# Fourth quarter of the first key unit behind the last turned latents, and the constants' wait at the score range

## The edit

The first stage now does all four quarters of the first key unit. The first three stay ahead of the last transposes of the latents, the fourth comes behind them. The second stage's list of quarters begins one later; the signal that the first unit is complete is given by the first quarter of the second unit, and the split of the next weights, which hung on the fourth quarter, is put at the start of the script. VectorE waits for the constants inside `score_range`, before the reductions, and no longer at the start of the block.

```diff
-EARLY_PARTS = 3
+EARLY_PARTS = 4
...
         if b >= BATCHES:
             if b == BATCHES + 1:
-                steps += [("early", part) for part in range(EARLY_PARTS)]
+                steps += [("early", part) for part in range(EARLY_PARTS - 1)]
             steps.append(("latT", b - 3))
+            if b == BATCHES + 1:
+                steps.append(("early", EARLY_PARTS - 1))
...
+    assert EARLY_PARTS == PARTS
+    script.append(("split", split_at[0]))
     put(KEYS_AWAY)
...
-        if part == PARTS - 1:
+        if part == PARTS - 1 or (u, part) == (1, 0):
+
             ins.then_inc(prod_done, 1)
...
         chain(nc.vector.memset(ones[:], 1.0))
-        dve.wait_ge(const_in, 32)
...
             e = ext[:, g, :]
             dve.wait_ge(added, after_group[g])
+            dve.wait_ge(const_in, 32)
             for side, op in ((0, ALU.min), (1, ALU.max)):
```

## What the kernel has to compute

```python
h = rmsnorm(x, g_norm)
proj = jnp.einsum('btd,de->bte', h, w_in)
(q_a, ckv, q_i, k_i, w_i, g_a, q_b, k_b, v_b, g_b, q_c, k_c, v_c, g_c) = jnp.split(proj, _SPLIT_AT, axis=-1)
ckv = rmsnorm(ckv, kv_norm_g)
...
rel = jax.nn.relu(jnp.einsum('bqhd,bsd->bqhs', qi, k_idx).astype(jnp.float32) * D_IDX ** -0.5)
score = jnp.einsum('bqh,bqhs->bqs', wi.astype(jnp.float32) * H_IDX ** -0.5, rel)
score = jnp.where(admissible[None], score, -jnp.inf)
_, idx = lax.top_k(score, k_sel)
...
z = jnp.einsum('bqhd,bshd->bhqs', qb, k).astype(jnp.float32) * D_HEAD ** -0.5
```

## The kernel as it stood

| | |
|---|---|
| time, median of 3 runs | 659.27 us (659.2 to 659.43) |
| profiled execution, its own time | 662.63 us |
| its span, slowest core (core 1) | 660.8 us |
| spans of the other cores | 649.8 to 654.4 us |
| TensorE, matmuls | 625.2 us busy (95%) |
| TensorE, weight loads | 550.9 us busy (83%) |
| VectorE | 420.9 us (64%) |
| ScalarE | 341.8 us (52%) |
| GpSimd | 107.3 us (16%) |
| mean granted clock, core 1 and the others | 0.991, and 0.994 to 0.998 |

### Its profile

One profiled execution on the slowest core, in us unless ns is written; L12 is line 12 of the kernel. 1 busy time (PEld: TensorE's weight loads), 2 busy tenths in 40 slices (PEclk: granted clock), 3 DMA queues, 4 the chain that ended last, 5 costly groups with the idle time before them and its releaser, 6 DMA issues. The chain is left out here.

```text
span 660.8 us, 11672 instructions; the slowest of 8 cores (649.8 to 660.8 us)
## 1 busy us (share of the span) xinstructions
PE 625.2 (95%) x4455; PEld 550.9 (83%) x4455; DVE 420.9 (64%) x719; ACT 341.8 (52%) x659; POOL 107.3 (16%) x94
## 2 busy tenths in 40 slices
PE   9998999999979999999999999999867989999995
PEld 4897999998978989997888888888756879888774
DVE  4666665468627544999999956776826435434624
ACT  3655566478646543244443125666447756566621
POOL 0151232100012101012005423020032511000000
PEclk9999999999999999999999999999979999999998
DMA  8999797655442341232104979799801210001801
GB/s 216 251 243 276 205 276 185 176 135 171 119 121 68 115 131 53 83 111 95 61 11 110 202 175 183 153 207 274 211 23 33 97 33 2 1 2 33 287 1 64
DMA packets 80697, 85.79 MB, mean 130 GB/s; under 512 B 9105, under 2 KB 70097, under 8 KB 79490
## 3 DMA queue, kind: packets, MB, share of 16 engines
q1 hardware_dynamic: 78226, 78.13, 45.1%
q0 software_dynamic: 2416, 6.91, 3.3%
HBM read 61.47 MB, written 18.30 MB: 121 GB/s over the span
## 5 line engine op out<-in xcount | busy, mean ns | idle before, releaser
L134 PE MATMUL ps<-h_hi,key_weights 128*128 128x416 f32 (+1 forms) x320 | 86.1, 350 | 2.4 <-PEq L300 1.9
L1163 PE MATMUL ps<-key_weights,h_hi 128*128 128x512 f32 (+1 forms) x272 | 85.2, 394 | 0.2 <-DVE m_stage L1391 0.2
L551 PE MATMUL ps<-h_hi 128*128 128x256 f32 (+1 forms) x240 | 69.6, 290 | 3.9 <-ACT p_stage L677 2.2
L551 PE MATMUL ps<-h_lo,h_hi 128*128 128x256 f32 (+1 forms) x240 | 68.2, 284 | 0.0
L551 PE MATMUL ps<-h_hi,h_lo 128*128 128x256 f32 (+1 forms) x240 | 67.4, 281 | 0.0
L134 PEld LDWEIGHTS ps<-h_hi,key_weights 128*128 128x128 f32 x320 | 58.7, 188 | 3.1 <-issue 2.9
L1163 PEld LDWEIGHTS ps<-key_weights,h_hi 128*128 128x128 f32 (+1 forms) x272 | 49.4, 182 | 13.4 <-issue 0.7
L1344 DVE TENSOR_SCALAR_CACHE_REDUCE plain_ki<-plain_first_keys,m_small 128x2064 f16<-128x2064 f32 x24 | 56.5, 2355 | 0.0
L134 PE MATMUL ps<-h_lo,key_weights 128*128 128x416 f32 (+1 forms) x160 | 55.9, 349 | 0.0
L1278 ACT ACTIVATE plain_qi<-m_row,m_small 128x1040 uint8<-128x1040 f32 x24 | 27.9, 1164 | 52.1 <-DVE m_small L1335 43.9
L1800 DVE TENSOR_TENSOR_SCAN m_rem<-m_rem,key_raw 128x1024 f32<-128x1024 f32 x16 | 36.7, 2292 | 28.5 <-ACT m_rem L1750 28.5
(11 more groups left out here) (276 smaller groups left out, 1431.2 us busy)
## 6 DMA issues: line engine op xcount, KB each, us to landing
p_xt<-in_x SPq DMA_DIRECT2D x16, 512.0 KB, 7.2
plain_h_hi<-in_w_own SPq DMA_DIRECT2D x15, 512.0 KB, 6.5
plain_h_lo<-in_w_own SPq DMA_DIRECT2D x15, 512.0 KB, 6.9
s_k_c<-m_stage SPq DMA_DIRECT2D x32, 208.0 KB, 2.3
h_hi<-s_k_c SPq DMA_DIRECT2D x8, 516.0 KB, 15.7
key_raw<-in_w_key SPq DMA_DIRECT2D x8, 512.0 KB, 4.6
plain_h_lo<-in_w_out SPq DMA_DIRECT2D x8, 512.0 KB, 4.4
plain_h_lo<-plain_h_lo SPq DMA_DIRECT2D x16, 224.0 KB, 2.7
```

The costliest lines, as they stand in the source:

```text
L134: ins = nc.tensor.matmul(bank[:, 0:c1 - c0], w, h, start=k == 0 and j == 0, stop=k == KT - 1 and j == 2, skip_group_check=True)
L551: ins = nc.tensor.matmul(out, w, h, start=k == 0 and j == 0, stop=k == KT - 1 and j == 2)
L1163: ins = nc.tensor.matmul(out, h, w, start=k == 0 and j == 0, stop=k == KT - 1 and j == 2, skip_group_check=True)
```

## Measured

The kernel needs nearly the same time, 0.3% more.

The changed kernel is slower by 0.3%: the ratio to the kernel before is 1.003, with a 95% interval of 1.0017 to 1.0043. That is about 2 us, where a gain of 2.6 us had been forecast. The median is 660.63 us over 20 runs, beside 659.3 us before, and the profiled execution took 660.43 us.

The account below looks back on a forecast made before the run. TensorE was taken to bound the kernel behind the seam; 1.1 us from the moved quarter plus 1.5 us from the constants gave 2.6 us, so 659.3 - 2.6 = 656.7 us, range 653.8 to 660.0 us.

Parts of the forecast that it names:

- TensorE bounds the kernel there: Behind the seam TensorE is busy 98.65 of 99 us, so idle time removed ahead of that stretch should reach the end.
- six products fit behind the last latent transposes: At the seam, six products taking 1.17 us fit into TensorE's 1.94 us of idle and hold nobody up.
- the forecast gain of 1.5 us: Without VectorE's wait for the constants, 1.5 us of the 1.68 us it holds TensorE at 196.48 is gained.
- that unit isn't earlier, but everything behind it is, by about 1.1 us: Second stage, one quarter fewer: the first score unit keeps its time, everything behind it comes about 1.1 us earlier.
- The strongest way to a slower kernel: From 440 to 480, reordered loads cost the last core some 4 us, its clock drops: about 662 us; chance of slower 0.10.

## Afterwards

### Why the prediction was wrong

The main cause: ScalarE reads its work in order, and the change moved its split of key weights (the copy that makes their high part) ahead of the relu of the second score unit, while the transfer that the split needs takes 4.4 to 5.0 us. ScalarE stood for 3.0 to 3.6 us, and with it, through relu and weighted sum, TensorE for 2.7 to 3.3 us on every core. With the splits alone put back in their old place among the score units, the stretch from the last latent transposes to the first value product fell from 119.8 to 116.7 us (mean of four cores at full clock), and the ratio to the kernel before from 1.003 (1.0017 to 1.0043) to 0.9981 (0.9955 to 1.0007), two intervals that don't overlap. With that split alone moved one quarter earlier in the kernel before, the stretch grew from 119.0 to 120.3 us, and the ratio was 1.0032 (1.0005 to 1.006).

That the later instructions stand behind a waiting one is what the Trainium skill says on the page "PSUM — Partial Sum Buffer", section "Engine vs sequencer instructions": the queues of ScalarE, VectorE and GpSimd are strictly first in, first out. The trace agrees: the second unit's scores were complete at about 194, and their relu ran at 197.59, right behind the split.

Point by point:

- That TensorE bounds the kernel there, so that idle time ahead of the value products and the search rounds counts, was right: in each kernel that was measured, a wait added or removed showed in the length of the stretch.
- That six products fit behind the last latent transposes at no cost was right. The idle time at the seam, where the second stage begins, fell from 1.94 to 0.85 us, and the next stage began 2.2 us after those transposes, as before.
- That VectorE's wait for the constants could go was right, but the forecast gain of 1.5 us was core 1's price. On the eight cores it had held TensorE for 0.5 to 1.8 us, mean 1.2 us with the short wait behind it. Moved alone, it shortened the stretch by 1.3 us.
- The step that failed is "that unit isn't earlier, but everything behind it is, by about 1.1 us", where the unit is the first score unit. It took every instruction behind the first score unit as moved by the same amount. The quarters moved by one place against the score units, and what hangs on quarters moved with them: the second unit's split went ahead of two relus. The weights did not become earlier by that much, since their transfer starts only when the first split is through, its low part on GpSimd included (issued at 192.43 before and 191.60 after, on time axes that differ by 0.83 us at the latent transposes, so at the same moment). The forecast counted what was removed and never asked what ScalarE's next instruction would be.
- The strongest way to a slower kernel was sought 250 us later, where the loads of the attention stages meet and the clock might drop. The main loss was not there: from the last value product to the first product at the end of stick-breaking the mean was 73.9 us before and 74.2 us after. But it is not ruled out for the rest. From that product to the end it was 175.1 and 175.9 us in the profiled executions, and around the wait ahead of it the clock fell on five cores after the change and on one before.

The stall costs twice. Behind it the granted clock fell on six of eight cores: in 4 us it was 0.57 to 0.68, a mix of the levels 1.2 and 2.4 GHz, and two neighbouring high products there took 0.89 us instead of 0.54 us. Cores with the drop needed 119.8 to 120.6 us for the stretch, cores without it 118.5 and 118.6 us, so the drop costs some 1.7 us. On the page "TensorE: Matmul & The Clock Gate", section "What's actually happening", the Trainium skill calls the lower clock the default, which activity releases. The trace agrees in so far as the fall came right behind the idle time, but a stall of the same length (2.8 and 2.9 us) left two cores at full clock.

As a sum for the mean core: 1.1 us for the quarter and 1.2 us for the constants are gained, some 0.7 us of smaller waits go too (0.4 us for VectorE at a key unit, and 0.3 us in the mean for the second group's queries). Lost are 3.0 us of new wait and 1.7 us on six of eight cores, less the one core that had the drop before, which is 1.1 us. That is 4.1 us lost against 3.0 us gained, so 1.1 us longer by the sum and 0.8 us by the trace.

What stays open is the last part of the way to the time. The stretch grew by 0.8 us and the time by about 2 us, with an interval that begins at 1.1 us. This isn't a matter of which core ends last: over the executions that the ratios count, the mean of all cores grew from 652.2 to 654.0 us and the slowest from 657.0 to 658.8 us, 1.8 us each. With the splits put back, the stretch was 2.3 us shorter than before, while the mean of all cores was 651.0 us and the slowest 655.8 us, 1.2 us less each (the standard error of a mean of all cores is 0.2 to 0.3 us). About 1 us lies between the two in the other kernels too, but for one. With the wait for the constants moved alone the stretch fell by 1.3 us and the mean of all cores by 0.3 us, to 651.9 us; with the split moved in the kernel before they grew by 1.3 and 2.6 us, to 654.8 us; only with the quarter moved alone they went together, by 0.9 and 1.0 us, to 653.2 us. The stretches are of one execution each. A stretch of the kernel before that was by chance about 1 us long in its one profiled execution would explain most of this, and a loss behind the stretch would too, by way of the clock around the last loads. Neither was isolated.

### What to carry to other kernels

When work in a shared script moves by one place, list for every engine what hangs on it, and look at the next instruction of each in-order engine: does its input exist yet, and who stands behind it? A split that waits 3.6 us for a transfer is harmless as long as nothing urgent is queued behind it, and costs all of it, and the clock on top, when a relu of the bottleneck's chain is. If a change of 0.3% is to be judged, compare a stretch between two fixed events on all cores, in more than one execution where that can be had, since the slowest core's time spreads by more than the effect.

### What was not expected of the hardware

- A stall of TensorE of about 3 us in otherwise full work was followed by the lower clock on most cores but not on all, and the fall began 0.7 to 1.6 us after TensorE had started again: after 2.7, 2.9, 3.0, 3.2, 3.3 and 3.3 us it fell, after 2.8 and 2.9 us it did not. With the split moved in the kernel before, the waits summed to 2.0 to 3.1 us, and three of eight cores fell. Before the change a wait of 1.8 us was followed by it on core 2, waits of 1.7 us on cores 0 and 1 were not.
- The transfer of 512 KB took 3.7 to 5.7 us from issue to landing, mean 4.6 us, where a 200 KB store was issued 2.0 to 3.4 us behind it (the eight cores before the change), and 4.4 to 5.0 us, mean 4.7 us, where it was issued 0.4 us behind it (after). With only the split moved in the kernel before it took 3.6 to 4.8 us, mean 4.0 us, with that store 1.7 to 2.2 us behind it, so a cost of the near store of up to 0.7 us is not ruled out.
